# Unused identity products on TensorE at the handovers between stages

## The edit

A helper issues `n` fp32 products of the 128x128 identity with itself into the first 128 columns of PSUM bank 1; nothing reads them. Fourteen stand behind a stage's last output product (the feed-forward stages but the last, and both output stages), seven behind the transposes of tile 1 (four feed-forward stages and the input stages of both mixers).

```diff
@@ build_program
+        def keep_busy(pe, n):
+
+            for _ in range(n):
+                pe.matmul(ps[:, 1, 0:P], ident[:], ident[:], start=True, stop=True)
@@ ffn_stage, TensorE
                     if take is not None:
                         turn_tokens(pe, got, 1)
+                        keep_busy(pe, 7)
                     up_pe(pe, 0, 0)
...
                         elif tile == tiles[-1]:
                             ins.then_inc(acc_done, 1)
+                    if not last:
+                        keep_busy(pe, 14)
```

## What the kernel has to compute

```python
def layer_norm(x, g, b):
    xf = x.astype(jnp.float32)
    mu = jnp.mean(xf, axis=-1, keepdims=True)
    var = jnp.mean(jnp.square(xf - mu), axis=-1, keepdims=True)
    return ((xf - mu) * lax.rsqrt(var + LN_EPS) * g + b).astype(x.dtype)

def swiglu(x, w_gate, w_up, w_down):
    return (jax.nn.silu(x @ w_gate) * (x @ w_up)) @ w_down

def second_block(x, mem, ...):
    ...
    for i in range(DEPTH_2):
        x = layer_norm(ALPHA * x + 0.5 * swiglu(x, ffn1_w_gate[i], ffn1_w_up[i], ffn1_w_down[i]),
                       ln_g[i, 0], ln_b[i, 0])
        ...
        proj = x @ rwkv_w_in[j]          # layer 1: x @ sb_w_in[j]
        ...
        x = layer_norm(ALPHA * x + heads @ w_out[i], ln_g[i, 1], ln_b[i, 1])
        x = layer_norm(ALPHA * x + 0.5 * swiglu(x, ffn2_w_gate[i], ffn2_w_up[i], ffn2_w_down[i]),
                       ln_g[i, 2], ln_b[i, 2])
    return x
```

## The kernel as it stood

| | before |
|---|---|
| median of 3 executions | 1599.81 us |
| profiled execution, its own time | 1602.2 us |
| span of the profiled execution | 1600.4 us |
| TensorE products (PE) busy | 1443.6 us, 90% |
| TensorE weight loads (PEld) busy | 1306.9 us, 82% |
| VectorE (DVE) busy | 962.0 us, 60% |
| ScalarE (ACT) busy | 674.6 us, 42% |
| mean granted TensorE clock | 0.944 of full speed |
| DMA, mean over the span | 161 GB/s |

### Its profile

How to read it: one execution, slowest core, us unless ns; L and a number is a source line. 1 busy time by engine, 2 the same in 40 slices (tenths; PEclk the granted TensorE clock), 3 DMA queues, 4 the chain that set the end, 5 groups by cost and what they waited for, 6 DMA issues and landing times. The chain is left out here.

```text
span 1600.4 us, 30883 instructions
## 1 busy us (share of the span) xinstructions
PE 1443.6 (90%) x12484; PEld 1306.9 (82%) x12484; DVE 962.0 (60%) x1275; ACT 674.6 (42%) x848; POOL 171.1 (11%) x190
## 2 busy tenths in 40 slices
PE   6999799997999988938858999989999895799997
PEld 4877599996999977928857999979999794689997
DVE  2666566667555565675537565666556646665656
ACT  4445545454333446442324334443343444343332
POOL 1450133320000022003300000000000002000000
PEclk8999899999999989969978999999999997899999
DMA  9964366663666625300015666656665340376662
GB/s 364 334 206 184 118 208 187 184 196 119 190 181 194 184 93 178 132 1 4 3 52 178 192 183 184 192 170 178 193 186 184 125 153 13 132 211 189 181 193 93
DMA packets 297971, 257.71 MB, mean 161 GB/s; under 512 B 7072, under 2 KB 274336, under 8 KB 294816
## 3 DMA queue, kind: packets, MB, share of 16 engines
q1 hardware_dynamic: 297888, 256.49, 51.4%
HBM read 255.42 MB, written 1.05 MB: 160 GB/s over the span
## 5 line engine op out<-in xcount | busy, mean ns | idle before, releaser
L137 PE MATMUL ps<-actT,a_parts 128*128 128x256 f32 x2176 | 620.4, 285 | 19.4 <-DVE actT L403 11.1
L138 PE MATMUL ps<-actT,a_parts 128*128 128x256 f32 x2176 | 615.3, 283 | 0.0
L139 PE MATMUL ps<-actT,a_parts 128*128 128x256 f32 x2176 | 614.6, 282 | 0.0
L137 PEld LDWEIGHTS ps<-actT,a_parts 128*128 128x128 f32 x2176 | 417.3, 192 | 32.1 <-issue 20.5
L138 PEld LDWEIGHTS ps<-actT,a_parts 128*128 128x128 f32 x2176 | 417.7, 192 | 4.2
L139 PEld LDWEIGHTS ps<-actT,a_parts 128*128 128x128 f32 x2176 | 417.1, 192 | 0.0
L1117 DVE TENSOR_TENSOR a_parts<-a_raw,a_parts 128x2048 fp32r<-128x2048 f32 x100 | 239.6, 2396 | 57.9 <-ACT a_parts L1114 57.7
L1114 ACT ACTIVATE a_parts<-a_raw 128x2048 fp32r<-128x2048 f32 x100 | 190.3, 1903 | 0.0
L1131 DVE TENSOR_TENSOR b_parts<-b_raw,b_parts 128x1024 fp32r<-128x1024 f32 x72 | 88.2, 1225 | 160.5 <-ACT b_parts L1128 160.5
L1128 ACT ACTIVATE b_parts<-b_raw 128x1024 fp32r<-128x1024 f32 x90 | 95.3, 1059 | 171.1 <-PE ps L139 171.1
L139 PE MATMUL ps<-b_parts,hid 128*128 128x512 f32 x400 | 158.3, 396 | 0.0
(11 more groups left out here) (344 smaller groups left out, 1743.3 us busy)
## 6 DMA issues: line engine op xcount, KB each, us to landing
a_raw<-in_ffn_w_gate SPq DMA_DIRECT2D x88, 512.0 KB, 4.0
a_raw<-in_ffn_w_up SPq DMA_DIRECT2D x88, 512.0 KB, 5.2
b_raw<-in_ffn_w_down SPq DMA_DIRECT2D x88, 512.0 KB, 3.2
arena<-in_mod_w SPq DMA_DIRECT2D x24, 1024.0 KB, 7.9
a_raw<-in_f_up_w SPq DMA_DIRECT2D x44, 512.0 KB, 5.0
b_raw<-in_f_down_w SPq DMA_DIRECT2D x22, 512.0 KB, 3.2
a_raw<-in_rwkv_w_in SPq DMA_DIRECT2D x10, 1024.0 KB, 5.2
a_raw<-in_sb_w_in SPq DMA_DIRECT2D x10, 1024.0 KB, 5.3
```

Source lines behind the costliest of these rows:

```text
L137: pe.matmul(out, lhs[0], rhs[0], start=start, stop=False)
L138: pe.matmul(out, lhs[0], rhs[1], start=False, stop=False)
L139: return pe.matmul(out, lhs[1], rhs[0], start=False, stop=stop)
```

## On the chip

New time over old: 0.9968, so close to no change.

| | before | after |
|---|---|---|
| median | 1600.78 us (18 executions) | 1595.72 us (18 executions, 1590.63 to 1598.78) |
| ratio after / before | | 0.9968, 95% interval 0.9960 to 0.9976 |
| profiled execution, its own time | 1602.2 us | 1594.83 us |
| span of the profiled execution | 1600.4 us | 1593.1 us |
| mean granted TensorE clock | 0.944 | 0.962 |

The change makes the kernel faster by 0.32%, about 5 us; 1590 us in a range from 1583 to 1597 had been forecast, a gain of 10 us.

What follows compares the result with a forecast made beforehand. TensorE is full without a break after a handover, so time lost there is kernel time. Six handovers gain 10.8 us; shifted transfers may eat a little, so 10 off 1599.81 gives 1590 us, between 1583 and 1597.

Steps and rivals of the forecast that it cites:

- The fillers fit into the waits, and the clock stays full: Handover near 1060 us: 14 fillers take about 3.1 us, 7 about 1.5, barely fitting waits of 3.71 and 1.70.
- Products at half clock give back half their time, less about 0.65 us where they then wait for operands: Near 864 us: full pace saves 2.7 of 5.5 us, some 0.65 lost again waiting for the next operands.
- The second transposes at full clock give 0.7 us more near 864: Handover near 864 us: the second transposes, also at half clock before, give 0.7 us at full clock.
- The handover into the first mixer gives 1.0 us: Handover near 588 us: estimated gain 1.0 us, as TensorE waits for a split weight right after.
- The other side: Clock falls anyway: fillers take 6 and 3 us, handovers cost up to 23, about 1615 us; slower by over 0.2%: 0.07.
- the sum of 10.8 us: Six handovers' estimated gains: 2.3 near 388, 1.0 near 588, 2.6 near 864, 1.5 near 1060, 1.6 near 1256, 1.8 near 1402.

## Afterwards

### Why the prediction was right in its direction and forecast twice the gain

A gain of 10 us was forecast, as the sum of six handovers, and 5.1 us were measured. A handover reaches from a stage's last output product into the first products of the next stage; TensorE waits there for the turned tokens, and the change fills that waiting with unused products (fillers), fourteen ahead of the transposes of tile 1 (the second transposes) and seven behind them.

The main cause of the measured outcome is the clock under the first products of the next stage. Before the change 2.9 to 5.7 us at half clock lay under the first 96 products of each stage behind a handover; after it none in five of the six. Those products take 11.5 to 12.1 us there instead of 12.8 to 13.8 us. With the handover into the first mixer, which lost, the six handovers gave back 5.9 us in the profiled pair; the medians of 18 executions each lie 5.1 us apart. (The two profiled spans lie 7.3 us apart, but 2.0 us of that is luck: it lies in the first block, ahead of every filler, which had 30.7 us at half clock in one trace and 23.9 in the other.) The feed-forward stages themselves are equal to 0.01 us, so nothing else in them changed. The Trainium skill, page "TensorE: Matmul & The Clock Gate", section "What's actually happening", says that a gate passes half of TensorE's clock pulses unless the engine has been busy recently; the traces agree, with PEclk at 0.50 or 1.00 and products at 11 to 12 or 20 in 2 us.

Step by step:

- *The fillers fit into the waits, and the clock stays full.* Right. They take 3.29 and 1.73 us (3.1 and 1.5 were estimated), in the wait the clock is 1.00 at all six handovers, and the first products start no later at five of them (0.20 us later at the second mixer, for another reason, below).
- *Products at half clock give back half their time, less about 0.65 us where they then wait for operands.* Right in kind and nearly in size: at the handover near 864 us the 4.98 us under the products would give 2.49, and 1.73 was measured, so 0.76 was lost, of which 0.40 us is idle time in the trace, ended by the splitting of the next operands. The forecast had counted 5.5 us at half clock there, from 867.6 us; the first product starts at 868.10. Its terms for this handover also add up to 2.75 us, where it wrote 2.6; 2.07 was measured.
- *The second transposes at full clock give 0.7 us more near 864.* This step failed there, and the same transposes gave nothing at the second mixer. The transposes did shrink, from 1.94 to 1.06 us, but the first product came only 0.34 us sooner near 864 us and 0.20 us later at the second mixer. After the change what sets it is VectorE's copy of the turned tokens, which ends only when GpSimd is done: about 0.15 us behind GpSimd's subtraction (part of the split of tile 0), or behind the fills of its masks that follow it. Turned sooner, the copy starts sooner and takes longer: 0.34 us before and 1.15 us after at the second mixer. With GpSimd's fills moved behind the tokens, the copy fell to 0.61 us and the first product came 0.58 us sooner there, 1.0 us sooner at the first mixer. That shows the cause for the fills; the subtraction was not moved, and its part is read from the ends alone. The Trainium skill, page "Advanced Engine Details and Errata", section "GPSIMD Details", says that GpSimd shares a read and a write interface with VectorE and conflicts with some of its instructions; these copies, which ended about 0.15 us behind a GpSimd instruction, agree.
- *The handover into the first mixer gives 1.0 us.* This is the largest miss: it lost 1.0 us. Its first product waited 8.0 us as before, since the copy, now 1.60 us long, ended behind GpSimd's fill. The full clock under the products that came next could give nothing, because the second weight chunk's products started 7.0 us after the first product in both kernels (7.01 and 7.02): they wait for VectorE to split that chunk. TensorE, faster now, stood still ahead of them for 2.89 us instead of 1.11 us, and the clock fell under the products that followed (3.4 us at 0.50): from the second chunk on they took 10.2 us instead of 9.2, which is the 1.0 us lost. With GpSimd's fills moved, these products ran at full clock and wait and products took 22.06 us instead of 25.25; the whole kernel took 1591.76 us, 0.9946 of the kernel before. With that second wait bridged by eleven more fillers they took 23.71 us, and in the trace most of it was lost again later in the mixer; the kernel took 1594.02 us, not clearly less than the change alone.
- *The other side: the clock falls all the same, the fillers run late, and the kernel takes 1615 us.* Partly seen, and not its cost. (From the forecast's own numbers, half of up to 23 us on 1599.8, it would be about 1611 us.) With the seven fillers behind the second transposes alone the clock fell in the long wait, and in the first of two profiles the first products came 0.8 to 1.3 us later than before at all four handovers into a feed-forward stage. Over two timings the kernel still did not take longer (0.9964 and 0.9977 of the kernel before): at these handovers the clock was back 1.3 us after the first product at the latest, against 3.8 to 5.0 us before.

So the sum of 10.8 us came out as 5.9: 2.0 us of the difference is the first mixer's handover, 1.1 us the second's, and 1.8 us the four others, where 0.8 us instead of 0.65 was lost at three of them and the transposes near 864 us gave 0.34 us instead of 0.7.

Of the two groups of fillers, the seven behind the second transposes are the ones that pay: alone they gave 0.9964 and 0.9977 of the time before. With the fourteen ahead of the transposes alone the clock was free to fall in the wait of 2.2 us behind the transposes, right as the products began, and the time was that of the kernel before (1.0005 and 0.9995). Still open is how the seven alone reach the time of both. In the two profiles of them the span without the first block is 5.1 us shorter than that of the kernel before: the five handovers other than the first mixer's give 3.6 and 4.6 us, the first mixer with its handover takes 0.4 and 1.2 us back, and the last mixer is 2.0 and 1.8 us shorter, with its half clock in another place. Why the last mixer gains is not shown.

### What to carry to other kernels

Half clock in a wait cost little here (the first products came 7.01 us after the last output product with the clock at half in part of the wait and 7.02 us at full clock, at two handovers; 0.34 us later at a third, and up to 1.3 us later where the seven fillers ran at half clock in it); half clock under the next stage's products cost a quarter to nearly half of its length, at the five handovers that gained. So unused products are worth most right in front of the work that must be fast, where they bring the clock back while the operands are still being made, and filling only an earlier wait can move the fall onto the work. Before counting on a faster engine, look for what ends the wait behind it: here a copy on VectorE that could not end before GpSimd was done.

### What the runs showed of the hardware that had not been expected

- The same VectorE copy of 128x256 fp32 values to fp32r took 0.29 us with GpSimd idle, and 0.61, 1.15 and 1.60 us in the kernel after the change where it began under a GpSimd instruction; each of these ended about 0.15 us behind a GpSimd instruction.
- The first block, with the same instructions in every kernel here, took 388.5 us with 20.5 us at half clock in it and 394.4 us with 36.6 us: that scatter of the clock goes with as much time as this change gives.
- With the same fillers, the clock fell in four of six handovers in one execution and in six in another. A single trace of such a kernel tells what can happen at a handover, not how often.
